# Attention of a hybrid diffusion step: scores by map with exchanged copies, transposing turns, first map's sums in the head norm

**Trace summary.** One profiled execution on the slowest core, in us unless ns is written; L12 is line 12 of the kernel. 1 busy time (PEld: TensorE's weight loads), 2 busy tenths in 40 slices (PEclk: granted clock), 3 DMA queues, 4 the chain that ended last, 5 costly groups with the idle time before them and its releaser, 6 DMA issues. The chain is left out here.

```text
span 4954.7 us, 72857 instructions
## 1 busy us (share of the span) xinstructions
PE 4614.2 (93%) x31538; PEld 3423.1 (69%) x31538; DVE 2416.1 (49%) x3707; ACT 937.0 (19%) x1633; POOL 449.3 (9%) x356
## 2 busy tenths in 40 slices
PE   8998799978999999999999999888987999999997
PEld 5774466648999657777766577677765577777554
DVE  4562788855666324222235465478877432222002
ACT  3110355542222212111100111111110111111001
POOL 1120000000000002122100021100000022121000
PEclk9999799979999899999999999999998999999998
DMA  5341000031100121111234222201102211112110
GB/s 193 112 141 41 1 1 1 1 150 30 24 22 17 55 83 36 34 43 34 72 121 135 89 102 78 99 13 41 33 21 72 78 34 35 43 42 76 36 35 39
DMA packets 299945, 286.46 MB, mean 58 GB/s; under 512 B 57504, under 2 KB 258569, under 8 KB 299178
## 3 DMA queue, kind: packets, MB, share of 16 engines
q1 hardware_dynamic: 272858, 191.43, 12.7%
q0 software_dynamic: 12240, 52.43, 3.0%
q10 hardware_dynamic: 14528, 37.94, 2.1%
HBM read 223.18 MB, written 58.59 MB: 57 GB/s over the span
## 5 line engine op out<-in xcount | busy, mean ns | idle before, releaser
L549 PE MATMUL acc<-arena 128*128 128x288 f32 x7504 | 1837.3, 408 | 21.9 <-ACT arena L604 11.3
L549 PEld LDWEIGHTS acc<-arena 128*128 128x128 f32 x7504 | 1429.8, 191 | 427.7 <-issue 16.1
L676 PE MATMUL acc<-arena 128*128 128x384 f32 x2880 | 940.8, 490 | 13.2 <-PEq L126 8.0
L676 PEld LDWEIGHTS acc<-arena 128*128 128x128 f32 x2880 | 549.9, 191 | 396.8 <-issue 22.8
L809 DVE TENSOR_TENSOR arena<-acc,arena 128x576 f32<-128x576 f32 x44 | 33.3, 758 | 847.7 <-PE acc L549 847.7
L736 DVE SCALAR_TENSOR_TENSOR arena<-acc,arena 128x128 f32<-128x128 f32 (+1 forms) x96 | 47.5, 516 | 630.5 <-PE acc L676 630.5
L604 ACT ACTIVATE arena<-acc 128x576 f32<-128x576 f32 x201 | 130.7, 650 | 1079.4 <-PE acc L549 1079.4
L1176 PE MATMUL acc<-arena 128*128 128x128 f32 x1296 | 203.4, 297 | 42.3 <-DVE arena L1291 39.0
L716 ACT ACTIVATE arena<-arena 128x384 f32<-128x384 f32 x96 | 50.2, 523 | 970.8 <-DVE arena L736 810.4
L1176 PEld LDWEIGHTS acc<-arena 128*128 128x128 f32 x1296 | 166.1, 197 | 88.2 <-issue 83.3
L1252 DVE TENSOR_REDUCE arena<-acc 128x1 f32<-128x512 f32 (+2 forms) x288 | 212.1, 760 | 26.2 <-PE acc L1169 19.2
(11 more groups left out here) (317 smaller groups left out, 5281.3 us busy)
## 6 DMA issues: line engine op xcount, KB each, us to landing
arena<-in_ffn_w SPq DMA_DIRECT2D x88, 512.0 KB, 5.0
arena<-in_ada_w POOLq DMA_DIRECT2D x24, 1024.0 KB, 5.6
arena<-in_ffn_w SPq DMA_DIRECT2D x14, 1408.0 KB, 7.1
arena<-scratch_x_d ACTq DMA_DIRECT2D x32, 576.0 KB, 9.4
arena<-in_ada_w ACTq DMA_DIRECT2D x8, 2048.0 KB, 9.6
scratch_z_d<-arena SPq DMA_DIRECT2D x28, 576.0 KB, 7.8
arena<-scratch_z_d SPq DMA_DIRECT2D x28, 576.0 KB, 4.8
scratch_x_d<-arena POOLq DMA_DIRECT2D x24, 576.0 KB, 4.1
```

The costliest lines, as they stand in the source:

```text
L549: last = pe.matmul(self.k.bank(bank + h, QC), left[:, q, :], right[:, q, h * QC:(h + 1) * QC], start=(q == 0 and p not in self.ON_TOP), st ...
L676: last = pe.matmul(k.bank(3 * (m % 2) + tc, TC), weight(m, kt), src(kt)[:, cols(tc)], start=(kt == 0), stop=(kt == n_k - 1))
```

**Starting point.**

| | us |
|---|---|
| three runs | 4953.23, 4953.65, 4959.08 |
| median of the runs | 4953.65 |
| span of the profiled execution | 4954.7 |
| PE busy over the span | 4614.2 (93%) |
| DVE busy | 2416.1 (49%) |
| ACT busy | 937.0 (19%) |
| POOL busy | 449.3 (9%) |

**Task.**

```python
def _diff_attend(q, k, v, lam):
    ...
        s = jnp.einsum('bhmqd,bhmkd->bhmqk', qi, k).astype(jnp.float32) * scale
        p = jax.nn.softmax(s, axis=-1)
        p = p[:, :, 0] - lam * p[:, :, 1]
        return jnp.einsum('bhqk,bhkd->bhqd', p.astype(v.dtype), v)

def _head_rms(o, g):
    of = o.astype(jnp.float32)
    y = of * lax.rsqrt(jnp.mean(of * of, axis=-1, keepdims=True) + 1e-5)
    return y.astype(o.dtype) * g
```

**Change tried.**

- The scores of an item are made map by map: first map at the start of PE's period, second map between turn 2 and turn 0. Of each map's three pieces the middle one (keys 512 to 1023) reads copies of queries and keys that lie 64 partitions away, so that successive pieces use different rows of the array. SP makes these copies during stage_keys, four transfers after each of four groups of units, for which the units' order goes through queries and keys by turns. The attention waits for them by a semaphore for each group.
- The queries carry the scale: a second pair of rotary tables is multiplied by it, and ACT scales the prompt's queries. The maxima then need no scaling and are taken in one reduction of 1280 columns for each map.
- The turns are transposes against the plain identity. The joined map is no longer divided by the first map's sum; the head norm takes that out, by adding 64 x 1e-5 times the squared sum to the sum of squares in place of the bias 1e-5. The 72 sums are kept, squared in stage_rwkv_pre, and added by twelve small matmuls between the sums of squares.
- ACT copies turn 2 out in place of DVE, and ACT's and DVE's orders in a period are new.

```diff
+SWAP_LO, SWAP_N = 512, 512
...
-    units = [(m, h) for m in range(8) for h in range(2)]
+    units = [(m, h) for t in range(4) for m in (t, 4 + t) for h in range(2)]
...
+            for of_keys in range(2):
+                sp.dma_start(cos[of_keys], consts["rope"][2 * of_keys]).then_inc(tab_in, 16)
+                sp.dma_start(sin[of_keys], consts["rope"][2 * of_keys + 1]).then_inc(tab_in, 16)
...
+            for t in range(4):
+                sp.wait_ge(roped, 4 * t + 4)
+                for h in range(2):
+                    here, there = slice(64 * h, 64 * h + 64), slice(64 - 64 * h, 128 - 64 * h)
+                    sp.dma_start(q2[here, t, :], qk[there, t, NP_:T]).then_inc(swapped[t], 16)
+                    sp.dma_start(qk[here, 4 + t, NP_:NP_ + SWAP_N], kc[there, t, SWAP_LO:SWAP_LO + SWAP_N]).then_inc(swapped[t], 16)
             sp.wait_ge(nk_out, 16)
...
+            act.activation(qk[:, 0:4, 0:NP_], qk[:, 0:4, 0:NP_], ACT.Copy, scale=scale)
...
+            def scores(n, m):
                 h = n % HEADS
+                r = 2 * (h % 2) + m
+                rows, other = slice(32 * r, 32 * r + 32), slice(32 * (r ^ 2), 32 * (r ^ 2) + 32)
+                at = 1536 * m
                 if n:
+                    pe.wait_ge(exped.sem, exped.at(n - 1, f"m{m}"))
+                if latent(n):
+                    if n < HEADS:
+                        pe.wait_ge(swapped[h // 2], 64)
+                    b = n // HEADS
+                    pe.matmul(k.psum[:, at:at + SWAP_LO], qk[rows, h // 2, cols(n)], kc[rows, h // 2, 0:SWAP_LO], start=True, stop=True)
+                    pe.matmul(k.psum[:, at + SWAP_LO:at + SWAP_LO + SWAP_N], q2[other, h // 2, 128 * b:128 * b + 128],
+                              qk[other, 4 + h // 2, NP_:NP_ + SWAP_N], start=True, stop=True)
+                    last = pe.matmul(k.psum[:, at + SWAP_LO + SWAP_N:at + NK], qk[rows, h // 2, cols(n)],
+                                     kc[rows, h // 2, SWAP_LO + SWAP_N:NK], start=True, stop=True)
...
-                    last = pe.matmul(k.bank(6)[:, i * 128:(i + 1) * 128], map_of(n, 0)[:, t * 128:(t + 1) * 128], scale[n % 4], start=True, stop=True)
+                    last = pe.transpose(k.bank(6)[:, i * 128:(i + 1) * 128], map_of(n, 0)[:, t * 128:(t + 1) * 128], k.ident)
...
                 if ok(n - 3) and latent(n - 3):
                     pe.wait_ge(copied[1], n - 2)
                     turn(n - 3, 2)
+                if ok(n):
+                    scores(n, 1)
...
                 if ok(n - 3) and latent(n - 3):
                     keep(n - 3, 1)
+                    keep(n - 3, 2)
+                if ok(n):
+                    exponentials(n, 0)
                 if ok(n - 2):
                     if n - 2 >= 6:
                         act.wait_ge(paired, (n - 8) // 2 + 1)
                     keep(n - 2, 0)
+                if ok(n):
+                    exponentials(n, 1)
...
+            def maximum(n, m):
+                dve.wait_ge(scored.sem, scored.at(n, f"m{m}"))
+                at = 2 * (n % 2) + m
+                dve.tensor_reduce(nmax[:, at:at + 1], k.psum[:, 1536 * m:1536 * m + keys_of(n)], AX.X, ALU.max, negate=True).then_inc(maxed.sem, 1)
...
             for n in range(PERIODS):
+                if ok(n):
+                    maximum(n, 0)
                 if ok(n - 1):
                     weights(n - 1)
+                    join(n - 1)
                 if ok(n):
+                    maximum(n, 1)
...
+            def add_eps():
+                pe.wait_ge(rsq_set, 1)
+                for b in range(n_blocks):
+                    a = NP_ + 128 * b if b < n_blocks - 1 else 0
+                    for g in range(a // TG, (a + 127) // TG + 1):
+                        lo, hi = max(a, g * TG), min(a + 128, (g + 1) * TG)
+                        pe.matmul(k.bank(6, TG)[0:32, lo - g * TG:hi - g * TG], rsq[:, b, 24 - 8 * g:56 - 8 * g], k.ident[:, lo - a:hi - a],
+                                  start=False, stop=False, skip_group_check=True)
...
+                    if t == 0 and between:
+                        between()
...
+            dve.memset(rsq, 0.0)
+            dve.drain()
+            dve.scalar_tensor_tensor(out=rsq[:, :, 24:32], in0=r0, scalar=DV * 1e-5, in1=r0, op0=ALU.mult, op1=ALU.mult).then_inc(rsq_set, 1)
```

More of the change, by code:

```diff
@@ L1142, in stage_attend @@
     pt = [k.tiles(at + j * NK, PKT, 128) for at in (H0, H0 + 3 * NK) for j in range(3)]
-    scale = [k.at(DIAG0 + 128 * j, 128) for j in range(4)]
     sm = lambda at, n=1: k.at(SM0 + 8 + at, n)
-    part, nmax, rsum, rcp, mix = sm(0, 4), sm(4, 4), sm(8, 4), sm(12, 2), sm(14)
+    nmax, rsum1, rcp, mix = sm(0, 4), sm(4, 2), sm(6), sm(7)
+    rsum0 = first_map_sums(k)
     nlam = k.at(SM0, 1)
@@ L1151, in stage_attend @@
     S = lambda name: k.sem(f"att_{name}")
-    scored, maxed, exped = Marks(S("scores"), ["first", "all"]), Marks(S("max"), ["m0", "m1"]), Marks(S("exp"), ["m0", "m1"])
+    scored, maxed, exped = (Marks(S(name), ["m0", "m1"]) for name in ("scores", "max", "exp"))
     joined, paired, out_done = S("joined"), S("pairs"), S("out_copied")
@@ L1159, in _ @@
         def _(pe):
-            def scores(n):
+            def scores(n, m):
                 h = n % HEADS
+                r = 2 * (h % 2) + m
+                rows, other = slice(32 * r, 32 * r + 32), slice(32 * (r ^ 2), 32 * (r ^ 2) + 32)
+                at = 1536 * m
                 if n:
[L1163 to L1166, removed]
-                        rows = slice(32 * (2 * (h % 2) + m), 32 * (2 * (h % 2) + m) + 32)
-                        src = kc[rows, h // 2, c:c + w] if latent(n) else qk[rows, 4 + h // 2, 0:NP_]
-                        last = pe.matmul(k.psum[:, 1536 * m + c:1536 * m + c + w], qk[rows, h // 2, cols(n)], src, start=True, stop=True)
-                        if c == 0 and m == 1 - int(not latent(n)):
-                            last.then_inc(scored.sem, 1)
+                    pe.wait_ge(exped.sem, exped.at(n - 1, f"m{m}"))
[8 more added lines that the diff above has]
+                                     kc[rows, h // 2, SWAP_LO + SWAP_N:NK], start=True, stop=True)
+                else:
+                    last = pe.matmul(k.psum[:, at:at + NP_], qk[rows, h // 2, 0:NP_], qk[rows, 4 + h // 2, 0:NP_], start=True, stop=True)
                 last.then_inc(scored.sem, 1)
@@ L1224, in keep, with exponentials @@
                                ACT.Copy).then_inc(copied[j], 1)
+            def exponentials(n, m):
+                at = 2 * (n % 2) + m
+                act.wait_ge(maxed.sem, maxed.at(n, f"m{m}"))
+                if m == 0 and n >= 4:
+                    act.wait_ge(turned[2] if latent(n - 4) else turned[0], n - 3)
+                if m == 1 and n >= 2:
+                    act.wait_ge(joined, n - 1)
+                act.activation(map_of(n, m)[:, 0:keys_of(n)], k.psum[:, 1536 * m:1536 * m + keys_of(n)], ACT.Exp, bias=nmax[:, at:at + 1],
+                               accum_out=rsum1[:, n % 2:n % 2 + 1] if m else rsum0[:, n:n + 1]).then_inc(exped.sem, 1)
             for n in range(PERIODS):
@@ L1402, in _, with sums @@
         def _(pe):
-            def sums(src, bank, ready, done):
+            def add_eps():
[6 more added lines that the diff above has]
+                                  start=False, stop=False, skip_group_check=True)
+            def sums(src, bank, ready, done, between=None):
                 for t in range(4):
@@ L2621, in build @@
         stage_project(k, A, Y, scratch, norm, projection)
-        stage_keys(k, A, Y, consts)
-        stage_attend(k)
+        swapped = [k.sem(f"swapped_in{t}") for t in range(4)]
+        stage_keys(k, A, Y, consts, swapped)
+        stage_attend(k, swapped)
         k.reuse_semaphores()
```

88 lines of the change are left out of this document (30 added, 58 removed).

**Predicted.** PE's queue with one hand-over was taken to set the head's period. The attention's -82 and +7 around it make 75 off the 4954.7 span, 4879.7; predicted 4879 us, range 4855 to 4928.

**After the run.** The edit saved 1.3% of the run time.

The changed kernel took 4888.63 us (median of 4877.56, 4881.77, 4895.49 and 4896.12), the kernel before 4954.22 in the same measurement: a ratio of 0.9866, 95% interval 0.9849 to 0.9882. The forecast was 4879 with a range of 4855 to 4928.

A forecast was written before the change was run, and what follows sets the result against it.

The forecast's parts named there:

- The period: PE's time per latent head in the attention: turns 1.52, scores 2.96, weighing with values 1.24, together 5.72 instead of 7.06 us.
- W: PE's block in each attention head that weighs with values, taken as 1.24 us.
- A loop binds: Rival, 13%: the attention's loop of maximum, exponential and join grows from 5.2 past PE, near 6.3 a head, about 4917 us.
- The overlap: Attention scores: a map's first two 512-column pieces, 64 partitions apart, run side by side in 0.96, so 1.48 a map.
- The rival's 7.36 a head: Rival, 6%: the exchanged copies don't overlap in the attention's scores; PE takes 7.36 a head, about 4985 us.
- Stays low: Rival, 5%: scores on 32 of 128 partitions keep the attention's clock low, 5.72 more for some 58 heads, about 5200 us.
- One sign named for a wrong prediction: The prediction is wrong if the clock falls inside the attention; other signs were single score loads or PE idling each head.
- The output copy: Attention: the copy of eight heads' outputs stands behind the second exponential, so PE waits some 0.9, seven times: 7 us.
- The attention's sum: 64 latent heads save 1.34 each, 86, less 7 for waits, plus 3 for prompt heads: -82 us.
- the parts taken as bounds: Attention: first heads may gain 0 to 2.7 each, taken at the same gain; prompt heads 0 to 10 in all, taken as 3.
- Around it: Costs outside the attention: two more tables 3, SyncE's last four copies 2, head norm 2; together +7 us.
- The head norm's term: Stage behind the attention: twelve small matmuls added between sums, worked out as 2.4, bounds 0 to 4, taken as 2 us.

The follow-up runs named there:

- turns as matmuls: The changed kernel with its ten turns a head issued as matmuls against the identity instead of transposes: 4957.69 us, ratio 1.0008.
- output copy first: The changed kernel with the copy of a block's outputs ahead of the second map's exponential in ScalarE's queue: 4879.72 us, ratio 0.9845.
- transposes alone: The kernel before with transposing turns and the first map's sums taken out in the head norm, old orders, no exchanged copies: 4935.76 us, ratio 0.9957.
- the kernel with four edits: Changed kernel with output copy before second exponential, unread transposes at attention's start, keys stage's ends put back, GpSimd's products behind VectorE's pieces: 4862.87 us.
- the kernel with five edits: The kernel with four edits, but unread transposes on both sides of the second map's scores and the head norm's epsilon ahead of its sums: 4851.73 us.
- the second set: The changed kernel measured once more, unaltered, on the same chip as the kernel with five edits: 4885.42 us, ratio 0.9859.
- the ends of the keys: The changed kernel with tables issued from ScalarE's queue and the last four exchange copies issued in the attention's stage: 4874.45 us, ratio 0.9845.
- GpSimd's products: The changed kernel with GpSimd's four products behind the attention waiting until VectorE has written its four pieces: 4876.30 us, ratio 0.9846.
- the warm start: The changed kernel with transposes nobody reads: 48 at the keys' end, more behind the second map's scores of heads 0 to 4: 4872.76 us, ratio 0.9834.

**Why the prediction was right, point by point.**

**The period.** 5.72 forecast, 5.75 measured, and each term of it: turns 1.52 and 1.53, a map's scores 1.48 and 1.48, W 1.24 and 1.25, VectorE's reduction 1.48 and 1.49. That TensorE's sum is the bound is shown from both sides: work added to it comes through in full (turns as matmuls), and with its last wait gone it is busy for 320.00 of 320.00 us (output copy first). "A loop binds" fell for this order; in the old one, with transposes alone, the chain through the second exponential did bind, at 6.53.

**The overlap.** Right: 0.86 a map where it is missing. The rival's 7.36 a head was right too as a price (7.46 at full clock), its 4985 was not: it left out that the clock would fall.

**The clock.** "Stays low" did not come about: 1.00 from 563.07, 3.2 us after the first W began (559.90), as forecast. One sign named for a wrong prediction did come, though: the clock fell inside the attention, once among the latent heads, for 3.41 us right behind the wait of the last eighth head, and cost 1.6 us. The earlier trace rows had it right that transposes alone go with a rising clock. But the rival was weighed at the wrong place: with scores on 32 rows that nothing overlapped as 4.68 of a head's 7.46 us, PE was never idle and yet stood at 0.50 for 34 us on end, at 0.64 in the mean; eight transposes more in each head held 1.00 for 487 us. The exchange thus also kept the clock, which no step of the prediction claimed.

**The output copy.** 0.9 seven times forecast, 1.03 measured (6.78 less 5.75), 0.96 of it the wait; its cause is shown.

**The attention's sum.** -82 forecast, -86.1 measured. From the seventh head to the last latent one the gain was 65.7, where 57 x 1.34 less 7 makes 69.4: the period is 0.03 longer than forecast, which is 1.7, and the fall of the clock is 1.6. The more came from the parts taken as bounds: the six first gaps shrank by 11.8 (58.0 to 46.2) where 6 x 1.34 = 8.0 was taken, the first scores to the first exponential by 1.5, and the prompt heads by more than 3, as from the last latent exponential to the end it is 29.6 instead of 36.6.

**Around it: the mis-sized step.** +7 forecast, +13.0 measured. The tables cost 2.34 in this profile (taken as 3; over eight profiles 2.3 to 3.8, so the estimate was better than this one profile says) and SyncE's last four issues 2.84 (taken as 2: they took 0.46 to 0.65 each, not the 0.41 of another issue). The head norm's term is the one that failed: "0 to 4, I take 2", measured 7.8. The matmuls themselves took 2.54, as worked out (2.4). What was missed is who works at that moment. Before, VectorE began its pieces 13.51 into the stage and GpSimd its products 15.79 into it; now GpSimd comes first, 14.38 against 16.14, and VectorE's pieces stand behind its products one by one: each ends 0.62 after one of the products ends. With GpSimd held back the pieces take 3.01 again and 3.9 us return. For the other 3.9 that kernel shows VectorE's start 2.63 later than before, of which the added matmuls are 2.54, and a fall of the clock within the second sums, 1.69 (9.64 against 7.95): 4.3, or 0.5 more than there is. In the kernel with four edits, whose second sums take 7.95, pieces 1.85 later than before stand against a stage 1.9 longer than 119.0; in that with five, whose epsilon runs ahead, 0.22 and 1.69 against 1.9. The Trainium skill ("SBUF — State Buffer", SBUF: two separate sides) says that VectorE, in its faster modes, and GpSimd contend for one pair of ports as for an exclusive lock, held for a whole instruction; the trace agrees in the waiting, 10.77 against 3.01, and does not tell the mode.

**The total.** 4879.7 by the span forecast, 4875.8 measured: the attention's 4 more and the untouched stretches' 5.9 less cover the 6 that went around it. That the three nearly cancel is luck. By the medians the gain is 65.6, not 75, and the median stands 10 above the forecast, as the profiled execution was the quickest of four in both measurements. The profile before in turn stood some 3 us above its median, not the 1 taken in the forecast: its span is 4954.7, and the changed kernel's time exceeds its span by 1.8. In the second set slower executions have a lower mean clock; in which stage they lose it no trace of one shows, so that stays open. The cold start alone does not explain it: the kernel with five edits spreads by 1.2 us and the changed one by 13 and 19, but two with the same cold start (those of the ends of the keys and of GpSimd's products) spread by 3.9 and 4.5, and the warm start by 16.3.

**What to carry to other kernels.**

When one engine's queue is full, an edit's price is its own records; add them up block by block from the timeline, and the period comes out to a few hundredths of a microsecond (5.72 and 5.75 here). What an added delay costs must be asked of the engines that it now meets: list what the other engines begin within the next few microseconds, as GpSimd beside VectorE here. And look at the granted clock by stretch, not by PE's busy share: a kernel that starts a stage with little for TensorE to do can gain from work that nobody reads (an attention of 408.4 us against 416.9 here).

**What the runs showed of the hardware.**

- With PE busy for 664.19 of 665.00 us, and matmuls on 32 partitions as 4.68 of a head's 7.46 us, the mean granted clock was 0.64, and 0.50 for 34 us on end; with eight 128x128 transposes a head more it was 1.00 for 487 us, behind a first 78 us at 0.50. The busier kernel was 152 us faster.
- Four 128x1152 instructions of VectorE took 10.77 to 12.53 us beside GpSimd's products (nine profiles), and 3.00 to 3.01 ahead of them (four).
- Two loads issued from a queue of their own, with 2 MB of tables in flight beside them from another, let PE begin 10.20 to 10.50 us after the stage's start (three profiles); behind the tables in one queue it was 10.40 to 11.83 (eight), with half the tables 8.06 and 8.24.
- An issue of an SBUF-to-SBUF copy of half the partitions held SyncE's queue for 0.46 to 0.65 us.
